# Q² and Q·U from one product of 256 columns, with each PSUM bank read by VectorE and ScalarE in turn

### What is the reference?

```python
A = jnp.where(strict, jnp.einsum('bhnid,bhnjd->bhnij', k_beta, k) * decay, 0.0)
rhs = jnp.concatenate([v_beta, k_beta * jnp.exp(g)[..., None]], axis=-1)
sol = lax.linalg.triangular_solve(eye + A, rhs, left_side=True, lower=True, unit_diagonal=True)
...
def step(S, inp):
    qd, w_c, u_c, a_c, ks, gl = inp
    v_new = u_c - jnp.einsum('bhck,bhkv->bhcv', w_c, S)
    o = jnp.einsum('bhck,bhkv->bhcv', qd, S) + jnp.einsum('bhij,bhjv->bhiv', a_c, v_new)
    S = S * jnp.exp(gl)[..., None, None] + jnp.einsum('bhck,bhcv->bhkv', ks, v_new)
```

### What does the change do?

One matmul per tile with 256 columns takes Q1T as weights and [Q | U] as the moving side, and gives Q² and QU side by side; two tiles fill one bank (QA for tiles 0 and 1, QB for tiles 2 and 3). Q, U and V now lie in one buffer. Each bank is read by both engines, one after the other: bank QA first by VectorE (W, tiles 0 and 1), then by ScalarE (Q2); bank QB first by ScalarE, then by VectorE. The bank is counted as taken by the second reader. The planned times put VectorE's half for QB at 13.85, behind the start of the pk operations (13.6); the whole operation stood at 13.4. By the new bank table Z (14.0) fills the bank of QA and Q2T (14.7) that of QB.

```diff
-INV = {"Q": 49.1, "QT": 49.7, "Q2": 52.1, "QU": 52.7, "Q2T": 54.7, "Q2W": 56.9, "Q4T": 57.5, "Q4W": 60.3}
+INV = {"Q": 49.1, "QT": 49.7, "QA": 52.0, "QB": 52.65, "Q2T": 54.7, "Q2W": 56.9, "Q4T": 57.5, "Q4W": 60.3}
...
-            uses.append((o + at, o + at + 1.6, (i, n)))
+            uses.append((o + at, o + at + (2.0 if i in ("QA", "QB") else 1.6), (i, n)))
...
-    UV = sbg("UV", [128, 2, 4, 128], F32R)
+    QUV = sbg("QUV", [128, 3, 4, 128], F32R)
...
 # TensorE
-                yield T * n + INV["Q2"]
-                wait_read(pe, ("Q", n))
-                wait_read(pe, ("QT", n))
-                four("Q2", Q1T, Q1)
-                yield T * n + INV["QU"]
-                pe.wait_ge(uv_ok, 2 * n + 2)
-                four("QU", Q1T, u)
+                for half, name in enumerate(("QA", "QB")):
+                    yield T * n + INV[name]
+                    if half == 0:
+                        wait_read(pe, ("Q", n))
+                        wait_read(pe, ("QT", n))
+                        pe.wait_ge(uv_ok, 2 * n + 2)
+                    wait_free(pe, (name, n))
+                    for jj in range(2):
+                        j = 2 * half + jj
+                        i = pe.matmul(bank((name, n))[:, jj * 256:(jj + 1) * 256].rearrange("p (a n) -> p a n", a=2),
+                                      lhsT=Q1T[:, j, :], rhs=QUV[:, 0:2, j, :], start=True, stop=True)
+                    filled((name, n), i)
                 yield T * n + INV["Q2T"]
-                four("Q2T", Q1, Q1T)
+                four("Q2T", q, Q1T)
                 yield T * n + INV["Q2W"]
-                wait_read(pe, ("QU", n))
+                wait_read(pe, ("QB", n))
...
-                wait_read(pe, ("Q2", n))
+                wait_read(pe, ("QA", n))
                 four("Q4T", Q2, Q2T)
...
 # ScalarE
-                for name, tile, at in (... ("Q2", Q2, INV["Q2"] + 0.8), ...):
+                for name, tile, at in (... ("QB", Q2, INV["QB"] + 0.7), ("QA", Q2, INV["QA"] + 1.7), ...):
                     yield T * n + at
                     wait_full(act, (name, n))
-                    taken((name, n), act.copy(out=tile[:].rearrange("p t n -> p (t n)"), in_=bank((name, n))[:, :]))
+                    if name in ("QA", "QB"):
+                        half = 2 * (name == "QB")
+                        if name == "QA":
+                            act.wait_ge(wa_ok, n + 1)
+                        i = act.copy(out=Q2[:, half:half + 2, :],
+                                     in_=bank((name, n))[:, :].rearrange("p (t a n) -> p t a n", t=2, a=2)[:, :, 0, :])
+                        if name == "QB":
+                            i.then_inc(q2b_ok, 1)
+                        else:
+                            taken((name, n), i)
+                    else:
+                        taken((name, n), act.copy(out=tile.rearrange("p t n -> p (t n)"), in_=bank((name, n))[:, :]))
...
 # VectorE
-                for name in ("QU", "Q2W", "Q4W"):
-                    yield T * n + INV[name] + 0.7
+                for name, at in (("QA", INV["QA"] + 0.7), ("QB", INV["QB"] + 1.2), ("Q2W", INV["Q2W"] + 0.7), ("Q4W", INV["Q4W"] + 0.7)):
+                    yield T * n + at
                     wait_full(dve, (name, n))
-                    if name == "QU":
-                        taken((name, n), dve.tensor_tensor(out=w, in0=UV[:, 0, :, :].rearrange("p t n -> p (t n)").bitcast(F32),
-                                                           in1=bank((name, n))[:, :], op=ALU.subtract))
+                    if name in ("QA", "QB"):
+                        half = 2 * (name == "QB")
+                        if name == "QB":
+                            dve.wait_ge(q2b_ok, n + 1)
+                        i = dve.tensor_tensor(out=W[n % 2][:, half:half + 2, :], in0=QUV[:, 1, half:half + 2, :].bitcast(F32),
+                                              in1=bank((name, n))[:, :].rearrange("p (t a n) -> p t a n", t=2, a=2)[:, :, 1, :],
+                                              op=ALU.subtract)
+                        if name == "QA":
+                            i.then_inc(wa_ok, 1)
+                        else:
+                            taken((name, n), i)
```

More of the change, by code:

```diff
@@ L200, in build_nc @@
     Xoff = sbg("Xoff", [128, 2, 4, 128], F32R)
-    Q1, Q1T, Q2, Q2T, Q4T = (sbg(n, [128, 4, 128], F32R) for n in ("Q1", "Q1T", "Q2", "Q2T", "Q4T"))
+    Q1T, Q2, Q2T, Q4T = (sbg(n, [128, 4, 128], F32R) for n in ("Q1T", "Q2", "Q2T", "Q4T"))
     xp = {s: sbg("xp" + s, [128, 515], F32R) for s in "kqv"}
@@ L277, in build_nc @@
     tail_ok, dg_ok = sem("tail_ok"), sem("dg_ok")
-    td_ok, dm_ok, ec_ok, qc_ok, nk_ok, pk_ok, sk_ok, xoff_ok, uvb_ok, uv_ok, s0_ok, o2_ok, q2_ok, rn_ok, mix_ok = (
-        sem(n) for n in ("td_ok", "dm_ok", "ec_ok", "qc_ok", "nk_ok", "pk_ok", "sk_ok", "xoff_ok", "uvb_ok", "uv_ok", "s0_ok",
+    td_ok, dm_ok, ec_ok, qc_ok, nk_ok, pk_ok, sk_ok, xoff_ok, uvb_ok, uv_ok, wa_ok, q2b_ok, s0_ok, o2_ok, q2_ok, rn_ok, mix_ok = (
+        sem(n) for n in ("td_ok", "dm_ok", "ec_ok", "qc_ok", "nk_ok", "pk_ok", "sk_ok", "xoff_ok", "uvb_ok", "uv_ok", "wa_ok", "q2b_ok", "s0_ok",
                          "o2_ok", "q2_ok", "rn_ok", "mix_ok"))
@@ L638, in invert @@
             def invert(n):
-                u, v, xo, w = UV[:, 0, :, :], UV[:, 1, :, :], Xoff[:, n % 2, :, :], W[n % 2]
+                q, v, xo, w = QUV[:, 0, :, :], QUV[:, 2, :, :], Xoff[:, n % 2, :, :], W[n % 2]
                 def four(name, left, right):
@@ L873, in invert @@
             def invert(n):
-                for name, tile, at in (("Q", Q1, INV["Q"] + 0.8), ("QT", Q1T, INV["QT"] + 0.8), ("Q2", Q2, INV["Q2"] + 0.8),
-                                       ("Q2T", Q2T, INV["Q2T"] + 0.7), ("Q4T", Q4T, INV["Q4T"] + 0.7)):
+                for name, tile, at in (("Q", QUV[:, 0, :, :], INV["Q"] + 0.8), ("QT", Q1T[:], INV["QT"] + 0.8), ("QB", Q2, INV["QB"] + 0.7),
+                                       ("QA", Q2, INV["QA"] + 1.7), ("Q2T", Q2T[:], INV["Q2T"] + 0.7), ("Q4T", Q4T[:], INV["Q4T"] + 0.7)):
                     yield T * n + at
                     wait_full(act, (name, n))
-                    taken((name, n), act.copy(out=tile[:].rearrange("p t n -> p (t n)"), in_=bank((name, n))[:, :]))
+                    if name in ("QA", "QB"):
[10 more added lines that the diff above has]
+                        taken((name, n), act.copy(out=tile.rearrange("p t n -> p (t n)"), in_=bank((name, n))[:, :]))
                 yield T * n + KEYS_AT + 0.8
@@ L1064, in spread @@
                     if n:
-                        wait_read(dve, ("QU", n - 1))
-                    dve.tensor_tensor(out=UV[:, u, :, :].rearrange("p t (b n) -> p t b n", b=8),
+                        wait_read(dve, ("QB", n - 1))
+                    dve.tensor_tensor(out=QUV[:, 1 + u, :, :].rearrange("p t (b n) -> p t b n", b=8),
                                       in0=UVc[:, :, u, :].unsqueeze(2).to_broadcast([128, 4, 8, 16]),
@@ L1072, in invert @@
                 w = W[n % 2][:].rearrange("p t n -> p (t n)")
-                for name in ("QU", "Q2W", "Q4W"):
-                    yield T * n + INV[name] + 0.7
+                for name, at in (("QA", INV["QA"] + 0.7), ("QB", INV["QB"] + 1.2), ("Q2W", INV["Q2W"] + 0.7), ("Q4W", INV["Q4W"] + 0.7)):
+                    yield T * n + at
                     wait_full(dve, (name, n))
-                    if name == "QU":
-                        taken((name, n), dve.tensor_tensor(out=w, in0=UV[:, 0, :, :].rearrange("p t n -> p (t n)").bitcast(F32),
-                                                           in1=bank((name, n))[:, :], op=ALU.subtract))
+                    if name in ("QA", "QB"):
[9 more added lines that the diff above has]
+                            taken((name, n), i)
                     else:
-                        wait_read(dve, ("QU" if name == "Q2W" else "Q2W", n))
+                        wait_read(dve, ("QB" if name == "Q2W" else "Q2W", n))
                         taken((name, n), dve.tensor_tensor(out=w, in0=w.bitcast(F32), in1=bank((name, n))[:, :], op=ALU.add))
```

### What did one profiled run look like?

One profiled execution on the slowest core, in us unless ns is written; L12 is line 12 of the kernel. 1 busy time (PEld: TensorE's weight loads), 2 busy tenths in 40 slices (PEclk: granted clock), 3 DMA queues, 4 the chain that ended last, 5 costly groups with the idle time before them and its releaser, 6 DMA issues.

```text
span 1131.2 us, 22860 instructions; the slowest of 8 cores (1111.5 to 1131.2 us)
## 1 busy us (share of the span) xinstructions
PE 978.7 (87%) x5445; PEld 639.1 (56%) x5445; DVE 590.1 (52%) x1414; ACT 586.5 (52%) x1122; POOL 576.7 (51%) x1437
## 2 busy tenths in 40 slices
PE   1385898998988889899999999889499999999997
PEld 1243676676666666677767666674144444444443
DVE  2643565757646656557657576533144444443333
ACT  4654567677666676666686776643122222222222
POOL 1206676777766777767777776713224444430000
PEclk9998899999989999989999999858799999999999
DMA  8502222223212122222231222105902222203443
GB/s 216 163 23 56 42 45 51 44 50 54 45 42 53 45 50 45 45 45 50 45 59 45 46 49 48 28 6 116 178 5 38 38 38 38 38 1 116 159 155 111
DMA packets 74718, 71.22 MB, mean 63 GB/s; under 512 B 39744, under 2 KB 56928, under 8 KB 74592
## 3 DMA queue, kind: packets, MB, share of 16 engines
q1 hardware_dynamic: 54032, 48.75, 15.3%
q0 software_dynamic: 20560, 21.01, 13.1%
HBM read 71.80 MB, written 18.94 MB: 80 GB/s over the span
## 4 chain that ended last, share of the span: by engine, by line
PE 48%; DMA 15%; DVE 12%; issue 11%; ACT 5%; SPq 4%; POOL 3%; DVEq 1%; ACTq 0%; POOLq 0%
PE p_pb L732 17%; PE p_pb L747 10%; PE p_pb L645 6%; PE p_pb L579 4%; DMA scr_x<-s_Xf 3%; PE p_pb L592 3%; DMA s_wbuf<-wsg 3%; DMA s_UVc<-scr_uv 3%; DMA scr_uv<-s_UVb 2%; SPq L386 2%; DVE s_td L1054 2%; DVE s_Xf L1010 2%; PE p_pb L605 2%; DVE s_Xf L1030 2%; DVE s_UV L1066 1%
## 5 line engine op out<-in xcount | busy, mean ns | idle before, releaser
L732 PE MATMUL p_pb<-s_hT,s_wbuf 128*128 128x512 bf16 x1024 | 225.2, 384 | 15.8 <-DMA s_wbuf<-wsg 15.8
L579 PE MATMUL p_pb<-s_hT,s_wbuf 128*128 128x512 bf16 x768 | 228.6, 395 | 0.5 <-DVE s_AQ L1033 0.5
L480 POOL TENSOR_TENSOR s_tw<-s_Xb,s_UVb 32x15 f32<-32x15 f32 (+7 forms) x480 | 141.2, 294 | 119.7 <-DMA s_Xb<-scr_x 67.1
L483 POOL TENSOR_TENSOR s_UVb<-s_UVb,s_tw 32x15 f32<-32x15 f32 (+7 forms) x480 | 144.8, 302 | 70.0 <-POOL s_tw L480 1.7
L732 PEld LDWEIGHTS p_pb<-s_hT,s_wbuf 128*128 128x128 bf16 x1024 | 101.1, 99 | 139.8 <-issue 21.7
L1066 DVE TENSOR_TENSOR s_UV<-s_UVc,s_diagm 128x512 fp32r<-128x512 f32 x64 | 68.8, 1114 | 121.6 <-DMA s_UVc<-scr_uv 120.9
L524 POOL TENSOR_TENSOR s_acc<-s_Bsb,s_acc 128x512 f32<-128x512 f32 x32 | 40.5, 1265 | 131.0 <-DVE s_xp L1130 131.0
L579 PEld LDWEIGHTS p_pb<-s_hT,s_wbuf 128*128 128x128 bf16 x768 | 63.4, 100 | 48.3 <-issue 10.0
L1119 DVE TENSOR_TENSOR s_xp<-p_pb,s_Csb 128x512 f32<-128x512 f32 x32 | 22.2, 693 | 124.5 <-PE p_pb L732 87.7
L1081 DVE TENSOR_TENSOR s_W<-s_W,p_pb 128x512 fp32r<-128x512 f32 x64 | 44.0, 687 | 53.1 <-PE p_pb L645 52.2
L605 PE MATMUL p_pb<-s_hT,s_wbuf 128*128 128x512 bf16 x256 | 70.4, 384 | 0.0
(11 more groups left out here) (160 smaller groups left out, 2278.7 us busy)
## 6 DMA issues: line engine op xcount, KB each, us to landing
s_wbuf<-wsg POOLq DMA_DIRECT2D x64, 256.0 KB, 4.7
s_xt<-x SPq DMA_DIRECT2D x16, 512.0 KB, 10.1
s_Grow<-scr_g SPq DMA_DIRECT2D x32, 256.0 KB, 3.4
scr_x<-s_Xf SPq DMA_DIRECT2D x32, 256.0 KB, 2.0
s_xr<-x SPq DMA_DIRECT2D x16, 512.0 KB, 4.3
y<-s_yt SPq DMA_DIRECT2D x16, 512.0 KB, 3.5
s_wo<-wout POOLq DMA_DIRECT2D x4, 1024.0 KB, 25.5
s_Xb<-scr_x SPq DMA_DIRECT2D x128, 8.0 KB
```

What stands on the lines that cost most here:

```text
L480: own.up(pool.tensor_tensor(out=tw[:, 0:i, i:16], in0=x[:, 0:i, i:i + 1].to_broadcast([32, i, 16 - i]), in1=u[:, i:i + 1, i:16].to_broadca ...
L483: own.up(pool.tensor_tensor(out=u[:, 0:i, i:16], in0=u[:, 0:i, i:16], in1=tw[:, 0:i, i:16], op=ALU.subtract))
L579: i = pe.matmul(bank(key)[:, :], lhsT=w[:, c, col[s]:col[s] + 128], rhs=hT[:, c, blk(tb)], start=(c == 0), stop=(c == 7))
L732: i = pe.matmul(bank(key)[:, :], lhsT=wbuf[n % 2][:, ch, col:col + 128], rhs=hT[:, ch, blk(tb)], start=(ch == 0), stop=(ch == 7))
```

### How long did it take before?

| | before |
|---|---|
| time, median of 3 runs | 1133.83 us (1126.59 to 1135.91) |
| profiled execution: its own time | 1132.95 us |
| its span on the slowest core (core 3) | 1131.2 us (cores: 1111.5 to 1131.2) |
| TensorE matmuls busy | 978.7 us, 87%, 5445 matmuls |
| VectorE busy | 590.1 us, 52%, 1414 instructions |
| ScalarE busy | 586.5 us, 52%, 1122 instructions |
| GpSimd busy | 576.7 us, 51%, 1437 instructions |
| chain that ended last | PE 48%; DMA 15%; VectorE 12%; issue 11%; ScalarE 5% |
| granted TensorE clock, mean of this core | 0.951 of full speed |

### What happened to the run time?

Change in run time: +2.8%.

The changed kernel takes 1164.85 us (median, 1159.70 to 1168.24) against 1131.82 us for the kernel before in the runs beside it: ratio 1.028, 95% interval 1.025 to 1.031. It is 33 us slower. The direction was forecast; the time lies just above the range.

A forecast was written before the change was run, and what follows sets the result against it. The prediction took VectorE's release of Q2T's bank, for which in-order TensorE waits, as the bound: +0.80 us x 32 blocks = +26 us at most, half taken off for slack, so +13 us, 1147 us, range 1127 to 1164.

The forecast's parts named there:

- TensorE stalls ahead of Q2T for VectorE's W.: Mid-block, Q2T fills the PSUM bank that W = U - QU empties; TensorE waited 22 times in 500 us, 0.47 us each.
- The half of W ends 0.80 us later.: On VectorE, W's second half stands behind the pk chain, ending at 538.35 us where the whole W ended at 537.55.
- Less matmul time gains little, since TensorE waits anyway.: Four wide products save 0.28 us per block, 9 us over 32, but ahead of the stall, mostly lengthening that wait.
- Z, which waits for two readers in turn, waits inside the same delay.: The projection Z, behind QA's bank, now waits for two readers in turn, but adds nothing beyond the 0.80 us delay.
- Part is absorbed where TensorE waits for something else; I take off half, +13 us.: Later TensorE waits, above all for UV (8.7 us in 8 waits), absorb half the delay, leaving +13 us.
- The sum without the discount, +26 us: Q2T's later release, 0.80 us in each of 32 blocks, gives at most +26 us before any slack absorbs it.

### Why was the prediction right in direction and too small?

The main cause of the 33 us is the one forecast: VectorE's second half of W = U - QU, the last reader of the PSUM bank that the products Q2T fill, stands behind the three small operations for pk (the factors by which X and yv are scaled), while the whole W had stood ahead of them, and TensorE stands still for it in every block. Two runs show it from both sides. With only W moved behind pk in the old kernel, everything else as it was, the kernel took 1151.3 us where the old one took 1128.8. With only that half moved ahead of pk in the changed kernel it took 1132.0 us. So this place in the order carries 2.1 of the 2.8 per cent when it is all that is changed and 2.5 when it is taken back (the ratio to the old kernel went from 1.028 to 1.003), and what is left of the change brings no gain. The number failed in the size of three terms: the delay was put too low, the slack that absorbs it too high, and the fall of the clock was left out.

Point by point:

- "TensorE stalls ahead of Q2T for VectorE's W." Right. The wait grew from 0.47 to 1.09 us each time.
- "The half of W ends 0.80 us later." The mechanism is right, the size was short: 1.10 us in the block laid beside it, 1.00 us as the median of all cores' blocks. Of the missing 0.30 us, 0.12 are that the first half displaced the pk chain more than the difference of the two durations says (the chain began 0.15 us earlier, not 0.27), and most of the rest a chain that took 0.91 us and not 0.74, with 0.29 us of waiting between its first two operations.
- "Less matmul time gains little, since TensorE waits anyway." Right, and more so. Four wide products take about 0.58 us and not 0.50, so 0.20 us a block are saved; with each product done twice, which puts back more than that, the kernel was not slower (1156.3 us, the changed kernel beside it 1167.7). With the wait for W mended too, the change was still 3 to 5 us slower than the old kernel.
- "Z, which waits for two readers in turn, waits inside the same delay." Right. With ScalarE reading the bank first, TensorE's wait ahead of Z fell from 0.80 to 0.35 us and the one ahead of Q2T rose from 1.09 to 1.51. With W's half ahead of pk the wait ahead of Z stayed at 0.71 us and cost next to nothing.
- "Part is absorbed where TensorE waits for something else; I take off half, +13 us." This is the step that failed. With W moved alone in the old kernel, TensorE's wait for W grew by 0.93 us a block and its other waits together shrank by 0.23: a quarter was absorbed, 0.70 us a block or 22.5 us came through. The waits meant did shrink (for the state S and for UV by 0.70 us a block), but the wait for ScalarE's kq grew by 0.40. Why the slack came back as a wait for kq was seen, not tested. The sum without the discount, +26 us, would have been 1160 us. That this is close to the 25.6 us by which the loop grew apart from the clock is in part luck: the delay was larger, and a part of it was absorbed.
- What the sum lacked altogether is the clock. Behind the two waits, which together are 1.9 us a block, the granted clock fell to 0.50, the 1.2 GHz level, for 3.4 us or more. Such short falls came 9.8 times a core in the loop where it had been 3.9 times. In lost full clock that is 11.4 us of the 37.0 by which the loop grew, the largest term that the sum missed. Doing each wide product twice shortened the waits to 1.45 us, halved the short falls (9.4 to 4.6) and took 11.1 us of lost clock away; the loop became 9.9 us shorter. The Trainium skill, page "TensorE: Matmul & The Clock Gate", section "A second HAM failure mode: psum-queue depth-cycling", describes such a case: another kernel, which cycles through PSUM banks, idles shortly and often between groups of matmuls, and its clock goes up and down. These traces agree in that no wait of TensorE was over 1.5 us between 200 and 700 us on the slowest core of the changed kernel, and yet the clock fell again and again.

Taken together: 22.5 us for the place of W; 26.0 us (1156.3 against 1130.2) with all of the change and about half of its short falls, so some 3 to 4 us for the two halves; and 7 to 11 us more where the clock falls too.

Here the two engines read a bank in turn; no run let them read it at once. The Trainium skill, page "PSUM — Partial Sum Buffer", section "PSUM bank collisions raise a hardware error", says that two different engines that access one bank at once, in the same group of 32 partitions, collide, reads against reads included; no run here shows it.

### What carries over to other kernels?

Where an engine that runs in order reaches a wait early, saving its work ahead of that wait is worth little or nothing. The order of small operations on the engine that releases it counts in every pass: here three quarters of the delay came through as time. When an operation is cut in two so that two engines can take turns, place the second half with the same care as the whole: what counts is who stands ahead of the last reader of a bank. Do not halve a delay for slack elsewhere by feel: waits that shrink can come back as waits for another engine, so add up all of the engine's waits, before and after a run with the delay alone.

### What did the runs show of the hardware?

More work for TensorE made its clock fall less. With about 0.58 us of matmuls added to each block ahead of two waits, the short falls in the loop went from 9.4 to 4.6 a core and the lost clock in it from 42.5 to 31.4 us. On the slowest core of the changed kernel no wait was over 1.5 us between 200 and 700 us. A single wait of 1.34 us a block brought 2.9 short falls a core behind it, 0.35 + 1.10 us brought 4.4, and 0.80 + 1.09 and 0.35 + 1.51 us brought 7.4 to 8.5; waits of 0.43 + 0.48 us and less brought none there. A matmul of Z (512 columns) took up to 650 ns in a fall; in the kernel before, where no Z lay in a fall, none took over 394 ns on any core.
